# Both halves of v's weights at once, and another order of the first stage, in a two-layer encoder on eight cores

### What does this kernel compute?

```python
def rms_norm(x, g):
    xf = x.astype(jnp.float32)
    y = xf * lax.rsqrt(jnp.mean(xf * xf, axis=-1, keepdims=True) + EPS)
    return (y * g.astype(jnp.float32)).astype(x.dtype)

h = rms_norm(x, norm_0)
z = h @ w_in_0  # (B, S, MIX0_IN)
a_u, a_v, a_gate, b_x, b_gate = jnp.split(z, ...)
# spatial_gating_mixer(u = a_u, v = a_v):
v = rms_norm(jax.nn.gelu(v), g_v)
mixed = jnp.einsum('hij,bcjhd->bcihd', w_s, v) + b_s.T[None, None, :, :, None]
...
```

### What was edited?

The waits that held back the two halves of v's weights, and the one that held back x's parts 1 to 3, are gone, so all of these transfers are asked for at the start. TensorE multiplies a pair of tiles with both halves soon after its h is there, and sums of the later parts stand between the products in a new order; the order of the banks follows. ScalarE's squares of v are taken out of `v_part` and put off by some tiles, and `norm_table` (a small Ln that loads the table ahead of a norm) is called in more places. TensorE gets 76 small matmuls on constants (`warm`) at the start, whose output is not used.

```diff
--- before.py
+++ after.py
@@ -87,30 +87,31 @@
     r8('n', 1)
     r8('v', 2, 0)
     r8('v', 3, 0)
+    r8('v', 0, 1)
+    r8('v', 1, 1)
     r8('n', 2)
-    r8('n', 3)
+    r8('v', 2, 1)
+    r8('v', 3, 1)
     r8('v', 4, 0)
     r8('v', 5, 0)
+    r8('n', 3)
+    r8('v', 4, 1)
+    r8('v', 5, 1)
     r8('v', 6, 0)
     r8('v', 7, 0)
     r8('n', 4)
-    r8('v', 0, 1)
-    r8('v', 1, 1)
-    r8('v', 2, 1)
-    r8('v', 3, 1)
-    r8('n', 5)
-    r8('v', 4, 1)
-    r8('v', 5, 1)
     r8('v', 6, 1)
     r8('v', 7, 1)
     r8('v', 8, 0)
     r8('v', 9, 0)
+    r8('n', 5)
     r8('v', 8, 1)
     r8('v', 9, 1)
-    r8('n', 6)
     for t in range(10, 18):
         r8('v', t, 0)
         r8('v', t, 1)
+        if t == 10:
+            r8('n', 6)
         if t == 14:
             r8('n', 7)
     for b in range(8):
@@ -441,8 +442,6 @@
         for i in range(4):
             x_part(0, i, 2 * i, 2 * i + 2)
         sp.e.dma_start(out=COLS[:], in_=d_cols[:, :, :]).then_inc(c_cols, 16)
-
-        sp.wait_ge(w_v[0], 16)
         for q in (1, 2, 3):
             for i in range(2):
                 x_part(q, i, 4 * i, 4 * i + 4)
@@ -552,11 +551,8 @@
         pool.e.memset(ONES[:], 1.0 / D).then_inc(ones_set, 1)
         pool.e.memset(EPSC[:], EPS).then_inc(eps_set, 1)
         pool.e.memset(MHALF[:], -0.5).then_inc(mhalf_set, 1)
-        pool.wait_ge(x_in[0][0], 16)
         for i in range(4):
             pool.e.dma_start(out=WV[:, 0, 2 * i:2 * i + 2, :], in_=d_wv[:, 0, 2 * i:2 * i + 2, :]).then_inc(w_v[i], 16)
-
-        pool.wait_ge(x_in[2][1], 16)
         for i in range(4):
             pool.e.dma_start(out=WV[:, 1, 2 * i:2 * i + 2, :], in_=d_wv[:, 1, 2 * i:2 * i + 2, :]).then_inc(
                 w_v[4 + i], 16)
@@ -775,15 +771,20 @@
             act.wait_ge(pe_grp, N['v', t, nb])
             act.e.activation(out=VB[:, t, nb * 512:(nb + 1) * 512], in_=bank('v', t, nb),
                              func=AF.Gelu_apprx_tanh).then_inc(v_gelu, 1)
-            if nb == 1:
-                act.wait_ge(v_gelu, N.nth['v', t, 1])
-                act.wait_ge(v_sum, t)
-                act.e.activation(out=JUNK[:], in_=VB[:, t, :], func=AF.Square, scale=1.0 / 32,
-                                 accum_out=ST[:, t:t + 1]).then_inc(v_sum, 1)
+
+        def v_squares(t):
+            act.wait_ge(v_gelu, N.nth['v', t, 1])
+            act.wait_ge(v_sum, t)
+            act.e.activation(out=JUNK[:], in_=VB[:, t, :], func=AF.Square, scale=1.0 / 32,
+                             accum_out=ST[:, t:t + 1]).then_inc(v_sum, 1)
 
 
         act.wait_ge(eps_set, 1)
         act.e.activation(out=RD[0][:, 0, :], in_=EPSC[:], func=AF.Ln).then_inc(ln_first, 1)
+        def norm_table(unused):
+
+            act.e.activation(out=unused, in_=EPSC[:], func=AF.Ln).then_inc(ln_first, 1)
+
         def norm_table(unused):
 
             act.e.activation(out=unused, in_=EPSC[:], func=AF.Ln).then_inc(ln_first, 1)
@@ -792,40 +793,52 @@
         norm_x(0)
         squares(1)
         norm_x(1)
-        squares(2)
-        squares(3)
         v_part(0, 0)
         v_part(1, 0)
+        squares(2)
+        v_part(2, 0)
+        v_part(3, 0)
         norm_table(RD[1][:, 0, :])
         norm_x(2)
+        v_part(0, 1)
+        v_part(1, 1)
+        squares(3)
+        v_part(2, 1)
+        v_part(3, 1)
+        v_squares(0)
+        norm_table(RD[0][:, 1, :])
         norm_x(3)
-        v_part(2, 0)
-        v_part(3, 0)
-        squares(4)
         v_part(4, 0)
         v_part(5, 0)
-        norm_table(RD[0][:, 1, :])
+        squares(4)
+        v_squares(1)
+        v_part(4, 1)
+        v_part(5, 1)
+        norm_table(RD[1][:, 1, :])
         norm_x(4)
         v_part(6, 0)
         v_part(7, 0)
         squares(5)
-        v_part(0, 1)
-        v_part(1, 1)
-        norm_table(RD[1][:, 1, :])
+        v_squares(2)
+        v_part(6, 1)
+        v_part(7, 1)
+        v_squares(3)
+        norm_table(RD[0][:, 2, :])
         norm_x(5)
-        v_part(2, 1)
-        v_part(3, 1)
-        squares(6)
-        for t in range(4, 8):
-            v_part(t, 1)
         v_part(8, 0)
         v_part(9, 0)
-        norm_x(6)
+        squares(6)
         v_part(8, 1)
         v_part(9, 1)
+        v_squares(4)
+        v_squares(5)
+        norm_table(RD[1][:, 2, :])
+        norm_x(6)
         for t in range(10, 18):
             v_part(t, 0)
             v_part(t, 1)
+            for k in ((t - 4,) if t < 14 else (2 * t - 18, 2 * t - 17)):
+                v_squares(k)
             if t == 14:
                 norm_x(7)
 
@@ -1409,6 +1422,11 @@
                 m = pe.e.matmul(p, HT[:, kc, t * 128:(t + 1) * 128], WV[:, nb, kc, :], start=kc == 0, stop=kc == 7)
             m.then_inc(pe_grp, 1)
 
+        def warm(n):
+
+            for _ in range(n):
+                pe.e.matmul(PS[:, N.bank['n', 3], 0:128], ONES[:], ONES[:], start=True, stop=True)
+
         def v_two(t, nb):
 
             p = [take('v', t, nb), take('v', t + 1, nb)]
@@ -1421,26 +1439,32 @@
                     if kc == 7:
                         m.then_inc(pe_grp, 1)
 
+        pe.wait_ge(ones_set, 1)
+        warm(32)
         sums(0)
+        warm(16)
         v_two(0, 0)
+        warm(8)
         sums(1)
+        warm(20)
         v_two(2, 0)
+        v_two(0, 1)
         sums(2)
+        v_two(2, 1)
+        v_two(4, 0)
         sums(3)
-        v_two(4, 0)
+        v_two(4, 1)
         v_two(6, 0)
         sums(4)
-        v_two(0, 1)
-        v_two(2, 1)
-        sums(5)
-        v_two(4, 1)
         v_two(6, 1)
         v_two(8, 0)
+        sums(5)
         v_two(8, 1)
-        sums(6)
         for t in range(10, 18):
             v_part(t, 0)
             v_part(t, 1)
+            if t == 10:
+                sums(6)
             if t == 14:
                 sums(7)
 
```

### What does the profiler show before the change?

One profiled execution on the slowest core, in us unless ns is written; L12 is line 12 of the kernel. 1 busy time (PEld: TensorE's weight loads), 2 busy tenths in 40 slices (PEclk: granted clock), 3 DMA queues, 4 the chain that ended last, 5 costly groups with the idle time before them and its releaser, 6 DMA issues.

```text
span 762.3 us, 15002 instructions; the slowest of 8 cores (754.6 to 762.3 us)
## 1 busy us (share of the span) xinstructions
PE 730.1 (96%) x5300; PEld 414.6 (54%) x5300; DVE 451.3 (59%) x711; ACT 368.9 (48%) x539; POOL 342.1 (45%) x306
## 2 busy tenths in 40 slices
PE   4799999999999999999999999999999999999984
PEld 1344455555565554555744444665666766756554
DVE  2546345555555998996232343435556786786767
ACT  1689953333343443343222121325567677677652
POOL 1104444443325555776332332439446646536431
PEclk9799999999999999999999999999999999999998
DMA  8860654220003941005433522689601423432514
GB/s 175 209 251 1 106 95 78 32 50 4 1 2 55 168 78 29 14 1 166 84 102 119 221 111 110 107 274 175 165 19 41 138 80 88 140 85 70 181 31 166
DMA packets 51224, 76.68 MB, mean 101 GB/s; under 512 B 18128, under 2 KB 38224, under 8 KB 48464
## 3 DMA queue, kind: packets, MB, share of 16 engines
q1 hardware_dynamic: 44528, 52.82, 21.7%
q0 software_dynamic: 6624, 22.91, 18.6%
HBM read 77.92 MB, written 16.78 MB: 124 GB/s over the span
## 4 chain that ended last, share of the span: by engine, by line
PE 84%; DMA 5%; DVE 4%; issue 2%; POOL 2%; ACT 2%; SPq 0%; DVEq 0%; POOLq 0%; ACTq 0%
PE ps L1451 34%; PE ps L1521 8%; PE ps L1518 8%; PE ps L1552 6%; PE ps L1560 6%; PE ps L1570 5%; PE ps L1409 4%; DMA XP<-xt 3%; PE ps L1419 3%; PE ps L1625 3%; PE ps L1611 3%; DMA WV<-w_v 2%; PE ps L1532 2%; PE ps L1476 1%; ACT PR L931 1%
## 5 line engine op out<-in xcount | busy, mean ns | idle before, releaser
L1451 PE MATMUL ps<-HT,UGA 128*128 128x512 bf16 (+1 forms) x640 | 130.6, 358 | 0.0
L931 ACT ACTIVATE PR<-ps 128x2048 bf16<-128x2048 f32 x48 | 89.9, 1873 | 22.3 <-PE ps L1611 22.1
L615 POOL TENSOR_TENSOR YB<-YB,SGF 128x512 bf16<-128x512 bf16 (+1 forms) x40 | 71.5, 1810 | 43.9 <-DVE YB L1176 30.0
L1451 PEld LDWEIGHTS ps<-HT,UGA 128*128 128x128 bf16 x640 | 61.0, 98 | 54.4
L594 POOL TENSOR_TENSOR M<-M,UC 128x512 f32<-128x512 f32 (+1 forms) x40 | 53.8, 1346 | 80.6 <-DVE M L1133 79.0
L691 POOL TENSOR_TENSOR Y<-ON,SG 128x512 bf16<-128x512 f32 x31 | 42.1, 1359 | 82.7 <-DVE ON L1241 82.7
L1196 DVE TENSOR_TENSOR XO<-ps,XO 128x512 f32<-128x512 f32 (+1 forms) x40 | 25.1, 637 | 77.4 <-PE ps L1521 74.7
L905 ACT ACTIVATE SQF<-XO 128x512 f32<-128x512 f32 (+1 forms) x40 | 23.5, 587 | 96.4 <-DVE XO L1196 93.6
L1521 PE MATMUL ps<-YB,WO 128*128 128x512 bf16 (+1 forms) x320 | 68.8, 358 | 0.0
L1518 PE MATMUL ps<-YA,WO 128*128 128x512 bf16 (+1 forms) x320 | 68.8, 358 | 0.0
L1451 PE MATMUL ps<-HT,WX 128*128 128x512 bf16 (+1 forms) x320 | 63.5, 358 | 0.0
(11 more groups left out here) (133 smaller groups left out, 1211.3 us busy)
## 6 DMA issues: line engine op xcount, KB each, us to landing
XR<-x_kept SPq DMA_DIRECT2D x8, 1024.0 KB, 7.3
out<-XR SPq DMA_DIRECT2D x7, 1024.0 KB, 4.8
x_kept<-XO SPq DMA_DIRECT2D x3, 2048.0 KB, 7.1
XO<-xt SPq DMA_DIRECT2D x5, 1024.0 KB, 5.9
XP<-xt SPq DMA_DIRECT2D x8, 512.0 KB, 9.7
XP<-xt SPq DMA_DIRECT2D x4, 1024.0 KB, 7.7
UGA<-w_uga POOLq DMA_DIRECT2D x8, 512.0 KB, 6.1
WO<-w_o POOLq DMA_DIRECT2D x8, 512.0 KB, 21.4
```

The source lines that it names most:

```text
L615: pool.e.tensor_tensor(out=y, in0=y, in1=SGF[n % 3][:, 0:w], op=ALU.mult).then_inc(yb_done, 1)
L931: act.e.activation(out=PR[i % 2][:, j, :, :].rearrange("p h q -> p (h q)"), in_=PS[:, 0:4, :].rearrange("p b n -> p (b n)"), func=AF.Exp, ...
L1451: m = pe.e.matmul(p[:, 0:size], w(kc), HT[:, kc, n0:n0 + size], start=kc == 0, stop=kc == 7)
```

### How long did it take before?

| | before |
|---|---|
| median of 3 runs | 762.21 us (761.33 to 762.57) |
| profiled execution, its own time | 763.96 us |
| its span | 762.3 us (cores 754.6 to 762.3) |
| TensorE busy | 730.1 us, 96% |
| VectorE / ScalarE / GpSimd busy | 59% / 48% / 45% |
| DMA, mean over the span | 101 GB/s |

### What was expected?

Transfers were taken to bound the first stage until 42 us, TensorE alone from 43 us. With 3.4 us won and an estimated 2 us taken back, it forecast 760.6 us, range 756.5 to 764.0.

### Did it help?

The kernel now needs 1.6% more time.

The changed kernel took 774.43 us (773.21 to 774.58, four runs) against 762.21 us of the kernel before: a ratio of 1.016, 95% interval 1.0147 to 1.0174. It is 12 us slower.

What follows compares the result with a forecast made beforehand.

Steps and rivals of the forecast that it cites:

- 3.4 us won: At tile 10: its products were to start at 62.6 us with one sum (1.73 us) still owed, against 67.75 us before.
- 2 taken back: Estimated 2 us loss: ScalarE's extra table switch and late norm of the sixth part, and weights trickling in at half clock.
- its rival: Clock low after 31 us, two pairs 3 us more each, ScalarE delays tile 10 by 2 more: 765 us; no own chance.
- What counts is how early TensorE can run without a break.: First stage: its time depends on how early TensorE starts running unbroken and whether that lasts until tile 10.
- The start at 30.5 us: TensorE's third part's sums: start once x's first three parts and all v's weights land, 28 to 31.5 us, say 30.5.
- 25 us forecast: From the 30.5 us start: six pairs of 3.45 us, three short sums and a long one, ending at 55.6 us.
- The wait at tile 10: Tile 10 needs its h: 1.6 us to the first, 5.4 for all eight, one pair covering half; start 62.6 us.

### Why was the prediction wrong?

The forecast was 760.6 us, a gain of 1.6; the change cost 12. (The forecast's own terms, 3.4 us won and 2 taken back, give 1.4 us and 760.8; those of its rival, two pairs of products at 3 us more each and 2 us more for ScalarE, give 766.8 us in place of the 2 us taken back, and not 765.)

**Main cause.** The change takes away what covered two norms, and TensorE waits for h twice: 5.00 us ahead of tile 10, where the sixth part of x begins, and 3.65 us ahead of tile 14, where the seventh does. All eight cores show both. Behind each wait the granted clock is low (0.50, which is 1.2 GHz, from 70 to 75 us on the slowest core), and 16 products take 5.0 to 6.5 us in place of 3.6. On core 0 that is 5.00 + 2.05 + 3.65 + 1.60 = 12.3 us. Moving VectorE's h of the seventh part ahead of its scalings won 5.9 us (768.5), giving the sixth part's norm two pairs of products as cover won 4.7 (769.7), and both together gave 762.0 us, the time of before within 0.1%. The second of these also saves ScalarE a switch of tables and moves its squares of x, so it shows the place of the loss, not the worth of the cover alone.

**"What counts is how early TensorE can run without a break."** This step failed twice: there was little to win by it, and the run did not stay unbroken. The forecast read it from the slowest core, where x's fifth part holds TensorE up until 43 us. On four of the eight cores of the old kernel's profile (1, 2, 5 and 6) TensorE already ran without a break from 30.5 to 31.4 us on; on the other four from 41.9 to 43.1. The changed kernel had the last of the weights at 32.9 to 34.1 us and ran from there, with more still to do. At equal work (tiles 0 to 9 multiplied, six parts summed) it was 1.95 us ahead on core 0, 3.4 ahead on core 7, 2.8 behind on core 5 (ahead on three cores, behind on five), level on the mean, and 0.5 us ahead from latest core to latest core, where the forecast had 3.4 won. Behind that point, at tiles 10 and 14, it lost 12.3 us (core 0); the forecast followed the work only as far as tile 10.

**The start at 30.5 us.** Mis-sized: TensorE began the third part's sums at 34.0 us on core 0 (33.8 to 35.0 on the eight). The products with the second half of the weights stand ahead of them and need its last quarter, which came at 33.2 us there, while the fourth part of x was still landing (VectorE could square its share at 35.8 us). Which of the queues was slower than in the forecast was not followed. From there to the end of the sixth part's sums the sum was right (25 us forecast, 25.06 measured), so the 3.5 us went through to tile 10.

**The wait at tile 10.** Seen, and taken too short: 7.0 us from sums to whole h, 3.5 beyond the one pair; measured 8.6 and 5.00. The missing 1.5 us are ScalarE's load of the norm's table, which began only when its squares of v were out of the way, at 59.2 us, when the sums were about to end. The "2 us taken back" had this and the clock in one sum, and the low clock was put at the start, where on seven of eight cores it did not occur (the first two pairs behind the weights took 7.07 us, full speed; 8.14 on core 3), and not behind the wait.

**The clock behind a wait.** Not in the forecast. Filling the two waits with matmuls whose result nobody uses kept the granted clock at 1.00 from 62 to 76 us, where it was 0.76, and gave 770.6 us: 3.8 us of the 12 are clock alone.

**The wait at tile 14.** Missed outright; the forecast has no term for it. VectorE has eight scalings by v's norm ahead of h of the seventh part, and works in order; with the squares of tile 7 put off behind tile 11, the norm was ready at 76.7 us and h was begun at 83.6. No line of VectorE's program was in the diff: what changed was when its waits are fulfilled.

**Are the early transfers a gain?** Not by themselves. Put into the old kernel alone they cost about 8 us (770.3): all asked for at once, the transfers share the queues, a half part of x takes 20 us to land, and the old orders need the fourth part of x early, which VectorE could square only at 36.3 us, 26.4 in the old kernel. The new orders alone, with the old transfers, gave 776.4 us. Each half of the change needs the other, and even with both waits repaired the kernel is where it was. Why not below: with both repairs TensorE began tile 10 at 63.0 to 64.6 us, on the mean of the cores 64.0, and the old kernel had done the same work at 60.5 to 65.9, on the mean 63.2. Its four late cores gained and its four early ones lost. On every core TensorE also waited 0.65 us for a bank in tiles 8 and 9. Each of these profiles is one execution, so how the cores are spread in others is not shown.

On the sharing, the Trainium skill ("DMA: Bandwidth & Descriptors", Queues, rings and completion order) says that an engine of the DMA takes turns between the queues that have work, packet by packet. The trace fits this without showing the turns: both queues' transfers took about twice as long to land, 9.7 to 19.1 us for x and 8.3 to 16.0 for the weights. On the clock the Trainium skill ("TensorE: Matmul & The Clock Gate", Part 1) says that the half clock is the default, and activity releases it. The trace agrees: from 62 to 76 us 0.76 was granted with the wait empty, 1.00 with it filled.

### What carries over to other kernels?

When an order of work is packed more tightly, list for each step that the main engine waits on how much other work lies between its request and its use, and compare that with the chain's length: here 3.6 us lay across a chain of 8.6. Look at every core before taking the slowest one's wait for the stage's limit: here half of the cores did not have it. Then follow each operation that is put off to all who wait for it, on engines that the change does not touch: an engine that works in order delays everything behind a wait, urgent or not. And the waits of 3.65 and 5.00 us on TensorE cost more than they lasted, 1.3 to 2.9 us more each.

### What was not expected of the hardware?

Matmuls of no use, 23 and 16 of 512 columns, made the kernel 3.8 us faster, as the 16 products behind each wait took 3.61 us in place of 5.0 to 6.5. And asking for a transfer earlier made it useful later: with everything in the queues from the start, the fourth quarter of x's first part was squared at 12.2 us on the slowest core of the changed kernel, 7.6 on that of before.
